# Attention units: the diagonal of 1/sum built on ScalarE, a new order on VectorE, later box sums, low slabs in four parts

### What does this kernel compute?

```python
logits = jnp.einsum('btkgd,btjkd->btkgj', qg, k_sel) * (A_HEAD_DIM ** -0.5)
logits = jnp.where(valid, logits, -jnp.inf)        # only the best-scored keys of each row
p = jax.nn.softmax(logits, axis=-1)
o = jnp.einsum('btkgj,btjkd->btkgd', p, v_sel)
...
outs.append((end[..., sl] - start) / cnt - extf[:, POOL_BUF:, sl])   # box sums of 2, 4, 8, 16 rows
y = jnp.einsum('btgc,gce->btge', d, w_grp) * scale
y = jnp.concatenate([oa, ob], axis=-1) @ w_out
```

### Which lines change?

The factor 1/sum goes into the diagonal on ScalarE: two Copies with a scale per row, in `inverse_diagonal(n)`, which stands right behind pt_copy(n-1) in ScalarE's order and raises a new semaphore `diag_done`; TensorE's flip waits for that. VectorE keeps the reciprocal alone. VectorE's turn n becomes o_lo(n-1), scale_rows(n+1), row_max(n+2), pooled_lo of the unit before, one mask step in units 1 to 4 (not 6 to 9), sample_max; scale_rows(0) moves ahead of row_max(1). GpSimd starts the box sums only when the exponentials of units 0 and 1 are done. And nine low slabs (5, 6, 7, "gd" and five around "ov") are subtracted in four instructions of 128 x 512 in place of one.

```diff
-            def lo(s, kc=KC):
+            def lo(s, kc=KC, parts=1):
 
                 pool.wait_ge(hi_done, s + 1)
-                pool.tensor_tensor(WLO[:, s % 2, 0:kc, :], RAW[:, s % 2, 0:kc, :], WHI[:, s % 2, 0:kc, :].bitcast(F32), ALU.subtract).then_inc(lo_done, 1)
+                for x in range(parts):
+                    k = slice(kc * x // parts, kc * (x + 1) // parts)
+                    ins = pool.tensor_tensor(WLO[:, s % 2, k, :], RAW[:, s % 2, k, :], WHI[:, s % 2, k, :].bitcast(F32), ALU.subtract)
+                ins.then_inc(lo_done, 1)
...
-                lo(s)
+                lo(s, parts=4 if s == 5 else 1)
...
-            lo(6)
-            lo(7)
+            lo(6, parts=4)
+            lo(7, parts=4)
...
             pool.wait_ge(klog, 32)
+            pool.wait_ge(exp_done, 2)
...
-            lo(gemms["gd"].slab0)
+            lo(gemms["gd"].slab0, parts=4)
...
-            lo(ov)
+            lo(ov, parts=4)
...
-                    lo(ov + 1 + VALUES_AT.index(u))
+                    lo(ov + 1 + VALUES_AT.index(u), parts=4)
...
+            def inverse_diagonal(n):
+
+                i, p = UNITS[n]
+                m, nk = blk(i)
+                act.wait_ge(p_ready, n + 1)
+                if n >= 2:
+                    act.wait_ge(pt_tr, n - 1)
+                for x in range(2):
+                    ins = act.activation(INV[0:m, n % 2, x, 0:m], IDN[0:m, 0:m], ACT.Copy, scale=ST[0:m, 1, 2 * n + x:2 * n + x + 1])
+                ins.then_inc(diag_done, 1)
...
             exps(0)
+            inverse_diagonal(0)
             exps(1)
             for n in range(len(UNITS)):
                 if n:
                     o_hi(n - 1)
                 pt_copy(n)
+                if n + 1 < len(UNITS):
+                    inverse_diagonal(n + 1)
                 if n + 2 < len(UNITS):
                     exps(n + 2)
...
                 dve.reciprocal(ST[0:m, 1, 2 * n:2 * n + 2], ST[0:m, 2, 2 * n:2 * n + 2]).then_inc(p_ready, 1)
-                dve.wait_ge(p_ready, 2 * n + 1)
-                if n >= 2:
-                    dve.wait_ge(pt_tr, n - 1)
-                dve.tensor_tensor(INV[0:m, n % 2, :, 0:m], IDN[0:m, 0:m].unsqueeze(1).to_broadcast([m, 2, m]),
-                                  ST[0:m, 1, 2 * n:2 * n + 2].unsqueeze(2).to_broadcast([m, 2, m]), ALU.mult).then_inc(p_ready, 1)
...
             row_max(0)
+            scale_rows(0)
             row_max(1)
             sample_left()
-            scale_rows(0)
             for n in range(len(UNITS)):
+                if n:
+                    o_lo(n - 1)
                 if n + 1 < len(UNITS):
                     scale_rows(n + 1)
-                if n:
-                    o_lo(n - 1)
                 if n + 2 < len(UNITS):
                     row_max(n + 2)
-                if n in POOLED_AT:
-                    pooled_lo(*POOLED_AT[n])
-                if 6 <= n < 10:
-                    sample_mask(n - 4)
+                if n - 1 in POOLED_AT:
+                    pooled_lo(*POOLED_AT[n - 1])
+                if 1 <= n < 5:
+                    sample_mask(n + 1)
                 for k in MASKS_AT.get(n, ()):
                     sample_max(k)
...
-                pe.wait_ge(p_ready, 2 * n + 2)
+                pe.wait_ge(diag_done, n + 1)
```

More of the change, by code:

```diff
@@ L375, in trunk @@
         pool_step, pd_ready, y_done, yhi, ylo = (sem(n) for n in ("pool_step", "pd_ready", "y_done", "yhi", "ylo"))
-        lg_ready, mx_ready, exp_done, tail_done, p_ready, pt_tr, pt_evac, pv_done, ohi, olo = (
-            sem(n) for n in ("lg_ready", "mx_ready", "exp_done", "tail_done", "p_ready", "pt_tr", "pt_evac", "pv_done", "ohi", "olo"))
+        lg_ready, mx_ready, exp_done, tail_done, p_ready, diag_done, pt_tr, pt_evac, pv_done, ohi, olo = (
+            sem(n) for n in ("lg_ready", "mx_ready", "exp_done", "tail_done", "p_ready", "diag_done", "pt_tr", "pt_evac", "pv_done", "ohi", "olo"))
         kv_in = [sem(f"kv_in{i}") for i in range(6)]
```

### What did one profiled run look like?

The page is one execution under the profiler, slowest core; times in us unless marked ns, Lnnn a source line. Parts: engine busy times, 40 slices in busy tenths (PEclk is TensorE's granted clock), DMA queues, the critical chain, the costliest instruction groups (busy, mean ns, idle before and its releaser), DMA issues.

```text
span 1699.5 us, 28406 instructions
## 1 busy us (share of the span) xinstructions
PE 1572.3 (93%) x11984; PEld 1470.0 (86%) x11984; DVE 544.2 (32%) x1089; ACT 553.9 (33%) x746; POOL 551.2 (32%) x206
## 2 busy tenths in 40 slices
PE   6878979898999999999888889999989999999996
PEld 5847847488999999999878887789989999999996
DVE  5299755624011101101317762233430111001113
ACT  4352445533433222223353232103333432122231
POOL 4411132333433334333344430002334433434240
PEclk9879999898999999999889986758989999999998
DMA  5422140231222232222222100044213222232221
GB/s 146 137 100 100 47 176 2 75 110 65 77 97 68 75 104 92 81 71 73 71 75 75 51 26 1 1 138 147 75 50 99 74 72 90 86 99 74 71 78 53
DMA packets 116840, 136.04 MB, mean 80 GB/s; under 512 B 5848, under 2 KB 111594, under 8 KB 114705
## 3 DMA queue, kind: packets, MB, share of 16 engines
q1 hardware_dynamic: 112949, 113.91, 21.2%
q0 software_dynamic: 3456, 20.97, 3.4%
q10 hardware_dynamic: 356, 0.03, 0.0%
HBM read 127.14 MB, written 7.94 MB: 79 GB/s over the span
## 4 chain that ended last, share of the span: by engine, by line
PE 84%; DVE 9%; ACT 3%; issue 2%; DMA 1%; POOL 1%; SPq 0%; DVEq 0%; ACTq 0%; POOLq 0%
PE PS L1824 67%; PE PS L2343 2%; PE PS L2380 2%; PE PS L2341 2%; DVE SC L1337 1%; DVE M L1331 1%; PE PS L2015 1%; DVE SC L1323 1%; PE PS L2091 1%; PE PS L2375 1%; PE PS L2359 1%; PE PS L2309 1%; PE PS L2031 1%; PE PS L1852 1%; PE PS L2322 1%
## 5 line engine op out<-in xcount | busy, mean ns | idle before, releaser
L1824 PE MATMUL PS<-HHI,WHI 128*128 128x280 f32 x2304 | 644.5, 297 | 19.1 <-DVE HLO L1259 10.8
L1824 PE MATMUL PS<-HLO,WHI 128*128 128x280 f32 x2304 | 639.9, 295 | 0.0
L620 POOL TENSOR_TENSOR WLO<-RAW,WHI 128x2048 fp32r<-128x2048 f32 (+2 forms) x89 | 365.6, 4107 | 776.9 <-ACT WHI L831 587.2
L1824 PE MATMUL PS<-HHI,WLO 128*128 128x280 f32 x2304 | 488.6, 294 | 0.0
L1824 PEld LDWEIGHTS PS<-HHI,WHI 128*128 128x128 f32 x2304 | 442.0, 192 | 24.8 <-issue 14.8
L1824 PEld LDWEIGHTS PS<-HLO,WHI 128*128 128x128 f32 x2304 | 441.9, 192 | 0.0
L1824 PEld LDWEIGHTS PS<-HHI,WLO 128*128 128x128 f32 x2304 | 371.9, 191 | 0.0
L831 ACT ACTIVATE WHI<-RAW 128x2048 fp32r<-128x2048 f32 x87 | 166.1, 1909 | 148.9 <-PE PS L1824 145.9
L1824 PE MATMUL PS<-ALO,WHI 128*128 128x280 f32 x704 | 193.0, 291 | 0.0
L1824 PE MATMUL PS<-AHI,WHI 128*128 128x280 f32 x704 | 192.9, 291 | 0.0
L1599 DVE TENSOR_TENSOR AT<-PS,SG 128x560 f32<-128x560 f32 x44 | 32.6, 742 | 473.4 <-PE PS L1824 473.4
(11 more groups left out here) (328 smaller groups left out, 1668.3 us busy)
## 6 DMA issues: line engine op xcount, KB each, us to landing
RAW<-in_ffn_w_gate SPq DMA_DIRECT2D x22, 1024.0 KB, 5.3
RAW<-in_ffn_w_up SPq DMA_DIRECT2D x22, 1024.0 KB, 5.2
RAW<-in_ffn_w_down SPq DMA_DIRECT2D x16, 768.0 KB, 4.7
RAW<-in_w_in_odd SPq DMA_DIRECT2D x12, 1024.0 KB, 5.3
RAW<-in_ffn_w_down SPq DMA_DIRECT2D x16, 640.0 KB, 4.2
RAW<-in_w_in_even SPq DMA_DIRECT2D x7, 1024.0 KB, 5.2
RAW<-in_w_out_even SPq DMA_DIRECT2D x4, 1024.0 KB, 5.1
SIN<-in_state_gla SPq DMA_DIRECT2D x8, 512.0 KB, 3.8
```

The lines of the kernel that those rows point to most:

```text
L620: pool.tensor_tensor(WLO[:, par, 0:kc, :], RAW[:, par, 0:kc, :], WHI[:, par, 0:kc, :].bitcast(F32), ALU.subtract).then_inc(lo_done, 1)
L1824: ins = pe.matmul(acc[a][:, half, 0:HALF], w[:, slot, k, c0:c0 + P], x[:, k0 + k, HALF * half:HALF * half + HALF], start=first and n == 0 ...
```

### How long did it take before?

| what | value |
|---|---|
| median of 3 runs | 1711.4 us |
| the three runs | 1711.46, 1711.40, 1698.61 us |
| the profiled execution's own time | 1701.34 us |
| its span, first to last instruction | 1699.5 us |
| TensorE busy, share of the span | 1572.3 us, 93% |
| VectorE, ScalarE, GpSimd busy | 544.2, 553.9, 551.2 us |
| mean granted TensorE clock | 0.925 of full speed |

### Did it help?

Faster: a run takes 0.94% less time than it did.

The changed kernel takes 1691.58 us (median of 20 runs, 1679.38 to 1700.74) where the kernel before, beside it on the same chip, takes 1707.65 us (20 runs, 1696.37 to 1721.14). The ratio is 0.9906, 95% interval 0.9884 to 0.9929: 16 us, 0.94%. The interval leaves out no change, but the difference is just under the 1% that I had taken for what a measurement can tell. I had said 1695 with a range of 1683 to 1707. Ratios leave out runs over 1.5% above the fastest of the same kernel; for two experiments where this matters all times are listed instead.

A forecast was written before the change was run, and what follows sets the result against it. TensorE, busy 93% of the span, was taken as the bound, idling mainly for VectorE's low half; terms summed to -10.2 us, 1691 from the profiled 1701.3, given as 1695 because runs lie on two levels, range 1683 to 1707.

The forecast's parts named there:

- Low half first, diagonal off VectorE: In the units, TensorE's four waits for VectorE's low half, 8.1 us, shrink to 0.9 us for pt_copy: gain 7.2.
- clock behind it: After TensorE's 3.52 us wait at 307.83 us, the fall to 1.2 GHz no longer comes: gain 2.3 us.
- pooled waits: Later pooled_lo: TensorE's two waits behind sample_max go, gain 1.1 us; second pooled products wait in units 5, 8, 11, cost 1.5.
- last two units: ScalarE's diagonal, 0.56 us a pair, has no cover only in the last two units: cost 0.3 us.
- The start: Ahead of flip(0), earlier reciprocal and diagonal and a shorter join in row_max(1): flip(0) near 254.05 us, gain 1.4.
- what the later box sums run into: From 255 to 266 us they meet joins of units 2 and 3 and the mask scan: cost 0.7 us, at most 1.4.
- Slabs: Four-part slabs: cost 0.2 us at the score steps (-0.4 to +0.6); gain 0.9 in layer 1 through an earlier copy.
- Everything behind the units should shift with it: All stages after the units hang on TensorE and should shift with it; the whole sum was -10.2 us.
- A: Waits move: pooled waits, box-sum collisions and diagonal at upper ends, clock falls elsewhere (2.3 us); about -5.5, 1696; chance 0.20.
- B: Clock stays up from 255.4 to 279.4 and 309.0 to 340.2: up to 9 us more, -19, 1682; chance 0.12.
- C: In some 17 units ScalarE's diagonal pair sets the pace from about 1.1 us; 5 us slower at 2 us; chance 0.05.
- D: The change does nothing, TensorE's own work filling the time the waits leave: 1701 to 1711 us; chance 0.05.

The follow-up runs named there:

- order_only: Changed kernel with the diagonal back on VectorE, behind the reciprocal, in the new order: 1690.93 us (6 runs), ratio 0.9904 to the kernel before.
- warm: Changed kernel with three idle TensorE multiplications, two between logits(0) and logits(1), one ahead of flip(0): median 1694.4 us (6 runs).
- warm_more: warm with two more idle multiplications, one ahead of logits(0) and a second ahead of flip(0): median 1689.2 us (6 runs).
- no_split: Changed kernel with all low slabs subtracted in one instruction again: 1704.82 us (12 runs), ratio 0.9972 to the kernel before.
- split_late: Changed kernel with slabs 5, 6 and 7 in one part again, "gd" and "ov" still in four: 1690.28 us (10 runs), ratio 0.9923.
- early_sums: Changed kernel without GpSimd's wait for two exponentials before the box sums: 1689.39 us (6 runs), ratio 0.9893 to the kernel before.
- best: Changed kernel with warm_more's five idle multiplications and the pooled low half ahead of row_max: 1682.70 us (6 runs), ratio 0.9832 to the kernel before.
- double_pair: Changed kernel with a second, unused pair of scaled Copies on ScalarE ahead of the diagonal: 1699.04 us (10 runs), ratio 0.9958.

### Why was the prediction right, and where its steps were not?

*Low half first, diagonal off VectorE, clock behind it, pooled waits, last two units.* For units 4 to 19 my terms were -7.2 - 2.3 - 1.1 + 1.5 + 0.3 = -8.8; measured -8.0. The values' waits are gone as said, NMS is 1.78 us in place of 4.66, the stretch at half clock behind the long wait is gone, and the pooled products wait exactly the 1.5 us of the sum. pt_copy's waits grew from 1.7 to 2.1 us, not by 0.9. Against that stands the clock at the end, for which the sum had no term: it falls 8.5 us before the end of the last values (at 329.5), before at 334.6, 5.6 us ahead of it. But the text credited ScalarE with a share that it has not: order_only is as fast.

*The start.* -1.4 predicted, -1.6 measured (8.55 to 6.92). Some 0.6 is the join of row_max(1), 0.16 us at 251.96 in place of 0.76, as said; the other 1.0 is the early reciprocal and diagonal: flip(0) begins 0.20 us after the last short instruction on SEEK has started (252.03), before 1.22 us after it (254.23).

*Units 0 to 3, "what the later box sums run into", +0.7.* This is the step that failed: +9.0. The collision is there (0.84 us in one join), but the time goes to TensorE's clock, for which the sum had no term. I expected no fall and "clock 1.0 from 264 to 330"; it was 0.5 until 281. I had read in the earlier trace rows that these units ran at 0.84 and took that as given for the changed kernel. Eight executions with the new order and no filling took 28.6 us here, whichever engine built the diagonal and whenever the box sums ran. Three with the old order took 19.6, 22.6 and 22.7, so against the other two the loss is 6.0 us. warm and warm_more show that filling TensorE's waits ahead of flip(0) brings the clock back. Why the old order let it rise sooner, the runs don't show. The length of the wait doesn't explain it: with the old order TensorE waited 2.3 to 3.3 us for flip(0), with the new one 1.3 to 2.0, and yet the clock was low for 14 to 24 us there and for 30 and more here.

*Slabs, +0.2 and -0.9.* Mis-sized. From the score steps that meet slab 5 to the first MAX8 it is 23.5 to 23.7 us where it is split and 24.2 to 24.4 where it isn't: some -0.7, outside my bounds. Where logits(0) then starts differs by 2.2 us between two executions of the changed kernel, so its -1.6 settles nothing. In layer 1 it is -2.8 rather than -0.9: 1.2 for the copy, 1.3 for a fall of the clock that no longer comes and 0.3 for LQ.

*"Everything behind the units should shift with it".* Wrong for the chunk loop, whose length differs with its clock, between two executions of one kernel too.

What the edits in the units win and lose all but cancels in the profiled pair (-1.6 + 9.0 - 8.0 = -0.6), and no_split's interval, 0.02 to 0.54% faster than before, allows that. So at the loop's start the change stood at -4.9 us in one execution and -7.2 in the other, against the -10.2 of the sum, and that the median came out near 1695, 16 us under that of the kernel before, is partly luck. The profiled execution of before was 6 us below its kernel's median, that of the changed kernel 7 us above. The two levels that I had put at 1691 and 1701 are several, and lie mostly in the loop.

*Rivals.* A named a clock that "falls somewhere else"; that happened, in units 0 to 3, at 9 us where it had 2.3. B's clock that stays up came only with the idle multiplications. B counted from the kernel before, at most half of 7.7 us for the first fall: warm's 19.58 us there are as long as the 19.60 before, warm_more's 17.04 are 2.6 shorter. Most of the 9.0 and 11.6 us against the changed kernel makes good its own loss. C is out at 0.67 us a pair. D is out in units 4 to 19, which became 8.0 us shorter.

*Open.* no_split and split_late differ by 14.5 us in the medians; in the profiled executions their loops start 3.0 us apart. The rest may lie in how often the loop runs at which clock, which no run counts: among three profiled executions without late parts it took 135.7, 135.7 and 143.4, among eleven with them 128.4 three times and 133.2 to 143.0 otherwise. One or two profiles a kernel don't give a frequency. The lengths are few, and they go by the execution as much as by the kernel: the changed kernel, early_sums and best all took 138.4 us, the changed kernel a second time 133.2. That the kernel has a part too is what double_pair's ten runs speak for, all within 3.3 us. Neither does the loop's start explain it: starts at 1016.2 and 1015.6 gave 128.4 and 138.4.

### What carries over to other kernels?

Put first in an in-order queue what a busy engine waits for; the new order as a whole brought 7.7 us in units 4 to 19 here, and with it the engine of the small product mattered 0.3 us (without it 3.1). Add to every sum of waits a term for the clock of each stretch that the edit makes denser or shifts, and try a few idle multiplications where TensorE waits ahead of small ones; here they shortened the stretch behind them, while the medians of warm and warm_more alone did not clearly follow (1694.4 and 1689.2 us). Before a difference of medians is given to an edit, find with two executions of one kernel which stretches differ by themselves.

### What did the hardware show that I had not expected?

TensorE can stay at its lower level for 29 us while it is busy for 28.77 of them (252 to 281, clock 0.50), and over a loop with 1.9 us idle in 138 the clock was 0.62. In the sample part it was busy for all of 42.2 us at 0.50, in 14 executions of 14. Being busy was not enough to bring the higher level back. Three multiplications of 448 columns whose result nobody reads, in waits of 1.9 and 1.3 us, shortened the next four units by 9.0 us, five by 11.6.

One loop of 642 unchanged matmuls took 128.4 to 143.4 us in 14 executions at granted clocks of 0.69 to 0.60, more than the whole change was to bring.
